# Two narrow projections: activations instead of weights held in TensorE, one product per part and chunk

## The edit

`narrow` and `pair_sums` go, and `small` takes their place: it holds 128x128 blocks of the activations in TensorE and moves the 16 columns of the weights' high or low part by, with the same three products as the wide stream, for each 128 tokens and each 128-row slice. That is 96 products of 16 columns per projection in place of 32 of 256 columns and 4 pair sums. The result has the tokens on the partitions at once, so the copy out of PSUM between the two and its two semaphores go, and in the second mixer one slot of the side work goes on every engine. The parts of the weights are now two tiles instead of one.

```diff
@@ tiles
-        pair_sum = sb("pair_sum", [2 * GR, GR])
-        ba_st = put("ba_st", [P, KD, 4 * H], F32R)
+        ba_hi = put("ba_hi", [P, KD, 2 * H], F32R)
+        ba_lo = put("ba_lo", [P, KD, 2 * H], F32R)
-        ba_col = over((B_LO + HB, HB))("ba_col", [4 * H, T])
...
@@ ScalarE, first mixer
                 act.wait_ge(ba_mm, 1)
-                nc.scalar.activation(ba_col[:], side[0:4 * H, 1, 0:T], ACT.Copy).then_inc(ba_out, 1)
-                act.wait_ge(ba_sum, 1)
                 act.wait_ge(rs, NORM["mix1"] + 1)
                 for m in range(M):
-                    op = nc.scalar.activation(ba[:, m], side[:, 1, T + m * 2 * H:T + (m + 1) * 2 * H], ACT.Copy,
+                    op = nc.scalar.activation(ba[:, m], side[:, 1, m * 2 * H:(m + 1) * 2 * H], ACT.Copy,
                                               scale=rstd[:, NORM["mix1"], m:m + 1])
@@ ScalarE, second mixer
                 act.wait_ge(lr_mm, 1)
-                nc.scalar.activation(lr_col[:], side[0:2 * GR, 0, 0:T], ACT.Copy).then_inc(lr_out, 1)
-                yield
-                act.wait_ge(lr_sum, 1)
                 act.wait_ge(rs, NORM["mix2"] + 1)
...
@@ TensorE
-            def narrow(bank, xT, pair):
-
-                n = pair.shape[2]
-                for k in range(KD):
-                    for h in range(2):
-                        op = MM(side[0:n, bank, 0:T], pair[:, k], xT[h][:, k], start=k + h == 0, stop=k + h == KD)
-                return op
-
-            def pair_sums(bank, col, n):
+            def small(out_col, bank, xT, hi_, lo_, n):
 
                 for m in range(M):
-                    op = MM(side[:, bank, T + m * n:T + (m + 1) * n], col[:, m * P:(m + 1) * P], pair_sum[:],
-                            start=True, stop=True)
+                    o = side[:, bank, out_col + m * n:out_col + (m + 1) * n]
+                    for k in range(KD):
+                        xh, xl = (xT[h][:, k, m * P:(m + 1) * P] for h in (0, 1))
+                        MM(o, xh, hi_[:, k], start=k == 0, stop=False)
+                        MM(o, xh, lo_[:, k], start=False, stop=False)
+                        op = MM(o, xl, hi_[:, k], start=False, stop=k == KD - 1)
                 return op
@@ TensorE, first mixer
-                narrow(1, xT, ba_st).then_inc(ba_mm, 1)
-                yield
-                pe.wait_ge(ba_out, 1)
-                pair_sums(1, ba_col, 2 * H).then_inc(ba_sum, 1)
-                for n in range(6, 10):
+                small(0, 1, xT, ba_hi, ba_lo, 2 * H).then_inc(ba_mm, 1)
+                for n in range(5, 10):
                     yield
@@ TensorE, second mixer
-                narrow(0, xT, lr_st).then_inc(lr_mm, 1)
-                yield
-                pe.wait_ge(lr_out, 1)
-                pair_sums(0, lr_col, GR).then_inc(lr_sum, 1)
+                small(0, 0, xT, lr_hi, lr_lo, GR).then_inc(lr_mm, 1)
                 yield
...
-                n = ATT_WARM + 5
+                n = ATT_WARM + 4
```

More of the change, by code:

```diff
@@ L322, in two_block_kernel @@
         lr2 = put("lr2", [P, M, GR])
-        lr_col = put("lr_col", [2 * GR, T])
         lrT = put("lrT", [GR, T])
@@ L327, in two_block_kernel @@
         lr_w = put("lr_w", [P, KD, GR])
-        lr_st = put("lr_st", [P, KD, 2 * GR], F32R)
+        lr_hi = put("lr_hi", [P, KD, GR], F32R)
+        lr_lo = put("lr_lo", [P, KD, GR], F32R)
         put = over((A_HI + HB, HB), (A_LO + HB, HB))
@@ L413, in two_block_kernel @@
         ba_mm = sem("ba_mm")
-        ba_out = sem("ba_out")
-        ba_sum = sem("ba_sum")
         ba_in = sem("ba_in")
@@ L466, in two_block_kernel @@
         lr_mm = sem("lr_mm")
-        lr_out = sem("lr_out")
-        lr_sum = sem("lr_sum")
         lr_in = sem("lr_in")
@@ L852, in s5 @@
                 act.wait_ge(ba_full, 16)
-                nc.scalar.activation(ba_st[:, :, 0:2 * H], ba_w[:], ACT.Copy).then_inc(ba_split, 1)
+                nc.scalar.activation(ba_hi[:], ba_w[:], ACT.Copy).then_inc(ba_split, 1)
                 yield
@@ L1096, in attention @@
             def attention():
-                n, n_junk = ATT_WARM + 5, False
+                n, n_junk = ATT_WARM + 4, False
                 for _ in range(ATT_WARM):
@@ L1101, in attention @@
                 act.wait_ge(lr_full, 16)
-                nc.scalar.activation(lr_st[:, :, 0:GR], lr_w[:], ACT.Copy).then_inc(lr_split, 1)
+                nc.scalar.activation(lr_hi[:], lr_w[:], ACT.Copy).then_inc(lr_split, 1)
                 yield
                 act.wait_ge(lr_mm, 1)
-                nc.scalar.activation(lr_col[:], side[0:2 * GR, 0, 0:T], ACT.Copy).then_inc(lr_out, 1)
-                yield
-                act.wait_ge(lr_sum, 1)
                 act.wait_ge(rs, NORM["mix2"] + 1)
                 for m in range(M):
-                    op = nc.scalar.activation(lr2[:, m], side[:, 0, T + m * GR:T + (m + 1) * GR], ACT.Copy,
+                    op = nc.scalar.activation(lr2[:, m], side[:, 0, m * GR:(m + 1) * GR], ACT.Copy,
                                               scale=rstd[:, NORM["mix2"], m:m + 1])
@@ L1481, in s5 @@
                 link(TS(r["ar"], r["ar"], 1.0, None, ALU.subtract))
-                dve.wait_ge(consts, 2)
-                TT(pair_sum[:], ident[0:2 * GR, 0:GR], ident[0:2 * GR, GR:2 * GR], ALU.add)
                 dve.wait_ge(ba_split, 1)
-                TT(ba_st[:, :, 2 * H:4 * H], ba_w[:], ba_st[:, :, 0:2 * H].bitcast(F32), ALU.subtract).then_inc(ba_split, 1)
+                TT(ba_lo[:], ba_w[:], ba_hi[:].bitcast(F32), ALU.subtract).then_inc(ba_split, 1)
                 yield
@@ L1802, in attention @@
                 dve.wait_ge(lr_split, 1)
-                TT(lr_st[:, :, GR:2 * GR], lr_w[:], lr_st[:, :, 0:GR].bitcast(F32), ALU.subtract).then_inc(lr_split, 1)
+                TT(lr_lo[:], lr_w[:], lr_hi[:].bitcast(F32), ALU.subtract).then_inc(lr_split, 1)
                 nc.vector.memset(sc[:], 0.0).then_inc(g_scin, 1)
-                yield
                 yield
```

## The program it belongs to

```python
h = rmsnorm(x, mix_norm_w[l])
proj = jnp.einsum("bld,de->ble", h, w_in[l])
u, qkv, z, b_raw, a_raw, g_s5, g_dn = jnp.split(proj, SPLITS, axis=-1)   # b_raw, a_raw: 8 columns each
...
beta = jax.nn.sigmoid(b_raw.astype(f32))
g = -jnp.exp(a_log.astype(f32)) * jax.nn.softplus(a_raw.astype(f32) + dt_bias.astype(f32))
...
u = rmsnorm_2(h, mix_norm[l]) @ w_in_mix[l]        # its last 16 columns: gate_lr
log_alpha = jax.nn.log_sigmoid((gate_lr @ w_alpha + b_alpha).astype(jnp.float32)) / GATE_LOGIT_NORMALIZER
```

## Baseline

| what | value |
|---|---|
| time, median of 3 runs (lowest to highest) | 3423.5 us (3423.38 to 3425.05) |
| time of the profiled execution | 3423.38 us |
| its span in the profile | 3421.8 us |
| TensorE products busy | 3344.7 us (98%) |
| TensorE weight loads busy | 2766.5 us (81%) |
| VectorE busy | 2010.2 us (59%) |
| ScalarE busy | 1569.6 us (46%) |
| chain that ended last | PE 69%, issue 22%, DVE 7%, ACT 1% |

### One profiled run, no edit

The page is one execution under the profiler, slowest core; times in us unless marked ns, Lnnn a source line. Parts: engine busy times, 40 slices in busy tenths (PEclk is TensorE's granted clock), DMA queues, the critical chain, the costliest instruction groups (busy, mean ns, idle before and its releaser), DMA issues.

```text
span 3421.8 us, 41275 instructions
## 1 busy us (share of the span) xinstructions
PE 3344.7 (98%) x15563; PEld 2766.5 (81%) x15563; DVE 2010.2 (59%) x2424; ACT 1569.6 (46%) x1975; POOL 41.3 (1%) x94
## 2 busy tenths in 40 slices
PE   7998999999999999999999999999999999999998
PEld 5777888888888888887888888888778888888886
DVE  4997885566566566465554454445545545445444
ACT  5655554454444444344543444444445444344343
POOL 2000000000000000000000000000000000000000
PEclk9999999999999999999999999999999999999999
DMA  6443334456655665655665665666446666666664
GB/s 168 142 133 110 111 105 130 137 182 207 199 185 184 189 186 185 194 183 167 188 189 192 190 187 194 191 190 192 145 139 194 199 192 190 195 188 189 195 189 150
DMA packets 306248, 596.72 MB, mean 174 GB/s; under 512 B 18410, under 2 KB 18913, under 8 KB 305329
## 3 DMA queue, kind: packets, MB, share of 16 engines
q1 hardware_dynamic: 305025, 591.71, 56.3%
q0 software_dynamic: 1072, 2.96, 0.4%
HBM read 592.50 MB, written 2.10 MB: 174 GB/s over the span
## 4 chain that ended last, share of the span: by engine, by line
PE 69%; issue 22%; DVE 7%; ACT 1%; DMA 0%; SPq 0%; DVEq 0%; POOL 0%; POOLq 0%; ACTq 0%
PE acc L1972 21%; PE acc L1974 21%; PE acc L1973 21%; DVE w_lo L1250 2%; PE tp L1984 2%; DVE qkvT L1707 1%; PE tp L2218 1%; PE tp L2223 1%; DVE rot L1572 1%; PE tp L2226 1%; DMA x<-in_x_dram 0%; PE side L2145 0%; ACT w_hi L675 0%; PE side L2132 0%; DVE p_c L1579 0%
## 5 line engine op out<-in xcount | busy, mean ns | idle before, releaser
L1250 DVE TENSOR_TENSOR w_lo<-stage,w_hi 128x1024 fp32r<-128x1024 f32 x1112 | 1355.9, 1223 | 1132.0 <-ACT w_hi L675 1131.3
L675 ACT ACTIVATE w_hi<-stage 128x1024 fp32r<-128x1024 f32 x1112 | 1170.7, 1059 | 1260.7 <-PE acc L1974 1246.5
L1972 PE MATMUL acc<-w_hi,b_hi 128*128 128x512 f32 x2560 | 1004.1, 392 | 5.2 <-DVE w_lo L1250 5.2
L1974 PE MATMUL acc<-w_hi,b_lo 128*128 128x512 f32 x2560 | 997.5, 390 | 0.0
L1973 PE MATMUL acc<-w_lo,b_hi 128*128 128x512 f32 x2560 | 996.9, 389 | 0.0
L1972 PE MATMUL acc<-w_hi,a_hi 128*128 128x512 f32 x1888 | 754.5, 400 | 23.1 <-DVE w_lo L1250 12.9
L1974 PE MATMUL acc<-w_hi,a_lo 128*128 128x512 f32 x1888 | 739.9, 392 | 0.0
L1973 PE MATMUL acc<-w_lo,a_hi 128*128 128x512 f32 x1888 | 739.4, 392 | 0.0
L1972 PEld LDWEIGHTS acc<-w_hi,b_hi 128*128 128x128 f32 x2560 | 481.1, 188 | 105.7 <-DVE w_lo L1250 6.1
L1974 PEld LDWEIGHTS acc<-w_hi,b_lo 128*128 128x128 f32 x2560 | 480.8, 188 | 100.7
L1973 PEld LDWEIGHTS acc<-w_lo,b_hi 128*128 128x128 f32 x2560 | 481.2, 188 | 97.6
(11 more groups left out here) (378 smaller groups left out, 1545.3 us busy)
## 6 DMA issues: line engine op xcount, KB each, us to landing
stage<-in_ffn_w_in_dram SPq DMA_DIRECT2D x352, 512.0 KB, 4.4
stage<-in_ffn_up_dram SPq DMA_DIRECT2D x176, 512.0 KB, 4.0
stage<-in_ffn_w_out_dram SPq DMA_DIRECT2D x176, 512.0 KB, 4.5
stage<-in_w_in_dram SPq DMA_DIRECT2D x144, 512.0 KB, 3.6
stage<-in_ffn_down_dram SPq DMA_DIRECT2D x88, 512.0 KB, 3.7
stage<-in_w_in_mix_dram SPq DMA_DIRECT2D x64, 512.0 KB, 4.0
stage<-in_s_glu_w_dram SPq DMA_DIRECT2D x32, 512.0 KB, 3.6
stage<-in_w_out_dram SPq DMA_DIRECT2D x32, 512.0 KB, 3.9
```

Source lines behind the costliest of these rows:

```text
L675: nc.scalar.activation(w_hi[:, s], stage[:, s], ACT.Copy).then_inc(hi_done, 1)
L1250: nc.vector.tensor_tensor(w_lo[:, s], stage[:, s], w_hi[:, s].bitcast(F32), ALU.subtract).then_inc(lo_done, 1)
L1972: nc.tensor.matmul(acc[:, s, m], xh, w_hi[:, r, kk], start=st, stop=False)
L1974: op = nc.tensor.matmul(acc[:, s, m], xl, w_hi[:, r, kk], start=False, stop=en)
```

## Timing with the edit

The edit cost 0.77% of the run time.

| | before | after |
|---|---|---|
| time, median (lowest to highest), us | 3423.44 (3423.14 to 3425.05) | 3449.2 (3445.24 to 3451.78) |
| ratio to before, 95% interval | | 1.0077 (1.0064 to 1.0089) |
| span of the profiled execution, us | 3421.8 | 3445.1 |
| TensorE products busy, us | 3344.7 | 3367.3 |
| mean granted clock of TensorE, share of full | 0.994 | 0.991 |

The kernel became slower by 25.8 us. All sixteen executions recorded of the changed kernel lie between 3445.24 and 3453.55 us; the profiled one is the shortest.

A forecast was written before the change was run, and what follows sets the result against it. TensorE, busy 98% of the span, was taken to bound the kernel. Each mixer's net +6.3 us made +12.6 us, less 2.4 us of waits, about +10 us: 3433.5 us, range 3426 to 3448 us.

The forecast's parts named there:

- The price of the short products at full clock: Both mixers' narrow projections: 96 products, each paced by its 128x128 load, at 0.11 us, 10.6 us a mixer.
- What went and what was given back: Per mixer some 4.3 us of old products and pair sums leave; shorter TensorE waits return 2.4 us in all.
- The waits of TensorE for split weights: One per mixer, 1.4 and 2.9 us; the first should go, the second shorten by 1 us.
- the 1 us that it counted there: Second mixer: the gate's chain comes one slot earlier, but table loads and passes mostly set the wait; 1 us returned.
- the fall of the clock: TensorE's clock halves in the short products: up to 10 us more in a mixer, possibly 3450 us; about one in five.

## Afterwards

### Why the prediction was wrong

The forecast was 3433.5 us in a range of 3426 to 3448, that is 10 us slower. The change made the kernel slower by 25.8 us, to 3449.2 us. The main cause is TensorE's clock: it fell to half in both runs of 96 short products, and that cost about 15 us of the 26. With the same products moving 128 columns in place of 16 the clock stayed at 1.00 in both, and the kernel took 3432.6 us, 16.6 us less.

- **The price of the short products at full clock was right.** A product behind its own 128x128 load was put at 0.11 us, with the load, not the columns, setting the pace. It measured 0.111 us at full clock, with 16 columns and with 128 alike. Two products of 128 columns behind loads of only 16 columns took 0.13 us together (2423.39 to 2423.52 us after the change), so the load's size does matter; two are few. The Trainium skill, page "TensorE: Matmul & The Clock Gate", section "LDWEIGHTS (loading the stationary operand)", has a load take its columns over 1.2 in ns, an estimate of 107 ns for 128: the measured pace is near it at full clock; at half clock the pace was 0.213 us, and there the measurement decides.
- **What went and what was given back was about right, one part by luck.** Per mixer 4.3 us of old products were to go and 10.6 us of new ones to come, +12.6 us in all, less 2.4 us of waits. The waits of TensorE for split weights fell from 1.4 to none and from 5.2 to 4.3 us, 2.3 us together. The forecast had seen only 2.9 of the 5.2 us, and the 1 us that it counted there is near the measured 0.9 by chance: with the clock held that wait fell to 2.7 us, so 2.5 us went. With the clock held, the run with 128 columns was 1.0026 times the time before, 9 us of 3424; 10 were forecast for this part.
- **The step that failed is the clock.** The sum priced all 96 products at full clock. The forecast knew the fall of the clock as a way to end slower still, up to 3450 us, gave it one chance in five and left it out of the sum; it is what happened. In the profiled execution the granted clock read 1.00 at 50 to 55 us, 0.69 at 55 to 60 us and 0.50 at 60 to 70 us, with TensorE busy 5.00 of 5.00 us in each 5 us. The 96 products took 15.26 and 17.16 us where 10.67 us is their time at full clock (+4.6 and +6.5 us), and the 9 and 8 wide products behind them, most of them at 0.43 in place of 0.23 us, lost 1.9 and 1.6 us. That is 14.6 of the 23.3 us between the two profiled executions. The forecast allowed up to 10 us a mixer for the short products, more than they lost, and nothing for the wide products behind them. By its own figures two such mixers would end at 3453.5 us, and its range stopped at 3448 us, below even the 3450 us it named.
- **Why the step failed.** The price was read from eight short products in a row, 0.81 us long, and carried over to 96 in a row. The trace before the change had rows that bore on the clock, and the forecast did not use them. From 313.36 us on, 24 short products stand in a row at full pace, eight of 32 columns and sixteen of one, with TensorE busy all the time, and the wide products behind them start 0.43 us apart:

```profile
313.36 0.98 PE L2132 MATMUL side<-s_C,state 128*128 128x32 f32 x8
314.17 1.93 PE L2177 MATMUL tp<-ones,sq 128*128 128x1 f32 x16
315.96 0.58 PE L1972 MATMUL acc<-w_hi,a_hi 128*128 128x512 f32 x1
316.34 0.63 PE L1973 MATMUL acc<-w_lo,a_hi 128*128 128x512 f32 x1
316.76 0.63 PE L1974 MATMUL acc<-w_hi,a_lo 128*128 128x512 f32 x1
```

```profile
315.00:320.00 5.00, 5.00 (x21) 4.14 (x22) 1.22 (x1) 3.77 (x6) 0.00 (x0) 0.66 0.02 7
```

The granted clock is 0.66 there with TensorE busy 5.00 of 5.00 us. So a busy TensorE did not keep its clock, before the change as after it. The Trainium skill, same page, section "Part 1: The HAM clock gate", tells of two levels, 1.2 and 2.4 GHz; the two levels agree with the trace (an estimate of one column a cycle gives 512 over 1.2 GHz, 0.427 us, the measured slow pace).
- **Splitting the run does not undo it.** Two halves of 48 with 12 wide products between them took 3446.9 us; the clock fell in three of the four halves and right behind the fourth. With the first mixer alone changed the kernel took 3432.4 us (3431.9 to 3439.5) with its 96 products in one run and 3440.9 us (3437.5 to 3441.0) with them in four quarters. In the traces the quarters ran almost wholly at full clock, but it fell right behind them or at their end and the wide products paid 6.7 us; 3.9 us more is a wait for VectorE that this order made itself.

The terms above, 12.7 us for the products at full clock less 2.3 us of waits and 14.6 us for the clock, come to 25.0 us, 1.7 more than the 23.3 us between the profiled executions. These two also differ where the change does nothing: from 290 to 470 us the granted clock was 0.93 before and 0.96 after. That this is the rest is not shown.

What stays open is what exactly about the short products made the clock fall: with 16 columns each it fell, with 128 it held, and nothing between was run. The first mixer's share was measured alone (1.0034, 1.0019 to 1.0048), the second's only by the trace.

### What to carry to other kernels

When the narrow operand is the moving one, every product pays a full 128-column load: 96 products of 16 columns cost 10.7 us at full clock where 32 products of 256 columns and four small ones had cost 4.3 us. Price such a run by the load, and then ask of the granted clock by stretch, not of the busy share, whether the run keeps it; the product stream behind pays as well. Look in the trace that you already have for short products in a row and the pace of what follows them. Where such a run can't be avoided, filling the products up to what the load hides is free: 128 columns took the same 0.111 us. Here that gave back 16.6 us, and the kernel was still 8.5 us slower than with the narrow operand held.

### What the runs showed of the hardware that was not expected

- TensorE's clock fell from 1.00 to 0.50 with TensorE busy in every us of the stretch, 2.4 to 5.5 us after the first product of 16 columns, and came back only 2.7 to 5.3 us into the wide stream.
- More work was faster: eight times the moving columns behind the same loads took 16.6 us off the kernel.
- At half clock the pace of short products behind 128x128 loads went from 0.111 to 0.213 us, and the shown time of one such load from 0.19 to 0.33 us (51.35 and 59.71 us after the change).
- Three runs of 24 short products, 2.6 us each, read a clock of 1.00, and the 4.4 us of wide products behind each of them read 0.61.
